# Decay factors of the gated linear-attention units as multiplied block factors, values one unit later, attention banks by head

## The chip, the cores and the metric

One core of a Trainium2 chip runs the whole program. The metric is the time on the device in microseconds, from the first to the last instruction with what lies around them. TensorE (PE) multiplies matrices into PSUM, VectorE (DVE) and ScalarE (ACT) work element by element, GpSimd (POOL) takes a few jobs, SyncE (SP) issues DMAs.

## What is computed

The reference runs a first block (feed-forward, recurrence, long convolution, feed-forward) and then a second block of two layers. The change touches the token mixing in the two layers of the second block alone. Layer 0 mixes 768 tokens (512 and 256 of context), layer 1 only outputs the 512, with the context's keys. The gated linear attention has four heads of 64, two directions, and per channel decays; two heads lie on the 128 partitions, so that there are four units, u = 0 to 3: tile u % 2 of the heads, backward for u >= 2.

```python
def step(state, inp):
    qc, kc, vc, gc = inp
    b = jnp.cumsum(gc.astype(jnp.float32), axis=2)
    b_last = b[:, :, -1:, :]
    new_state = (jnp.exp(b_last[:, :, 0, :])[..., None] * state
                 + jnp.einsum('bhsk,bhsv->bhkv', kc * jnp.exp(b_last - b), vc))
    ...
    diff = jnp.where(lower_tri, b[:, :, :, None, :] - b[:, :, None, :, :], -jnp.inf)
    a = jnp.einsum('bhtk,bhsk,bhtsk->bhts', qc, kc, jnp.exp(diff))
    o = (jnp.einsum('bhts,bhsv->bhtv', a, vc)
         + jnp.einsum('bhtk,bhkv->bhtv', qc * jnp.exp(b), state))
```

The log gate is `log_sigmoid(lr @ w_gate + b_gate) / 16`. Beside it stands window attention: eight query heads over two key heads, blocks of 128 queries against up to three local blocks and two of context, with a sink.

## The kernel before

Stages follow each other (`STAGES`); each engine has its own instruction list, written out by hand, and waits on semaphores that a `Tally` counts. Activations lie channel-major: 128 channels on the partitions, tokens along the free dimension. A weight tile of 128 by 1024 arrives by DMA, ScalarE rounds it into a high part (`split_tile`, L541), the rest is the low part, made in the second block's mixing by GpSimd (L3070); a projection is three products per tile (L444, L490), in eight steps of 128 rows.

`pe_gla` (L2401) is the mixing stage. After the projections of values, queries, keys and output gates the four units run in order 0, 1, 2, 3. A unit cuts the tokens into chunks of 128, and the lower triangle of a chunk into seven levels of blocks of 64, 32, ..., 1 tokens (`LEVELS`): at a level with blocks of b, queries in every second block meet keys in the block beside it. For that VectorE takes the prefix sum of the log gates (`dve_cum`, L1283), subtracts the value at each block's seam (`dve_seam`, L1312), ScalarE exponentiates each half (`act_level`, L1209), and VectorE multiplies one half by keys and the other by queries (`dve_make_z`, L1426): the tile Z of the level. TensorE multiplies Z with itself (L1166) into one of two PSUM places (`mslot`); VectorE copies the result under a mask into P (L1457), or for blocks of 64 and 32 ScalarE copies it block by block (`act_put`, L1276). Z has two buffers.

Each unit begins with keys times decay, transposed (L1073), copied by ScalarE (L1264), multiplied with the values into states (L1151), copied by ScalarE (L1239) and chained by VectorE (L1473). It ends with P times values plus states times queries (L1181, L1184), which VectorE adds to `oacc` (L1490). Between the levels TensorE runs steps of projection tiles (`pe_between`): one tile in unit 0, two in each other unit, with 768 columns or 512 (layer 1, but for the last unit). After the last unit's values comes one more projection tile, then `pe_head_norm` (L1493), which waits for ScalarE's squares of `oacc` (L1504), sums them, runs a projection tile and spreads the result.

`pe_attention` (L2695) walks over pairs of heads for each block of queries: scores (L2734), VectorE adds a mask and takes the smallest negated score (`top`, L2900), ScalarE exponentiates (L2812), TensorE transposes the probabilities by blocks (L2751), ScalarE copies them (L2819), TensorE multiplies with the values (L2771), and spreads the inverse sums (L2765), which VectorE made as 128 equal columns (L2910). VectorE scales (L2919, L2921). The transposes use both banks of one PSUM slot (up to 640 columns), the value products the two banks of the other in turn.

Of the kernel before, what the change touches and what calls it, by code (L numbers as in the profile page):

```python
# [17 lines left out]
ALU = mybir.AluOpType  # L18
# [7 lines left out]
P = 128  # L26
# [11 lines left out]
LEVELS = (64, 32, 16, 8, 4, 2, 1)  # L38
BLOCK_LEVELS = (0, 1)
# [99 lines left out]
def build(nc, ins, out):  # L139
# [4 lines left out]
    with ExitStack() as ctx:  # L144
# [123 lines left out]
        u2, end2 = unit_space("u2", 0, NT, 2)  # L268
        assert end2 <= 9216, end2
# [23 lines left out]
        rsum = at("rsum", [2, 2, HD], A["xx_hi"] + 4 * 648 + 4 * 640 + 2 * NT)  # L293
# [116 lines left out]
        pt_ready = semaphore("pt_ready")  # L410
        ao_done = semaphore("ao_done")
# [7 lines left out]
        own_ready = semaphore("own_ready")  # L419
        k_stored = [semaphore(f"k_stored{s}") for s in range(5)]  # L420
# [719 lines left out]
        def pe_gated_unit(pe, tally, U, vt, toks, ktok_ready, between, head, gate):  # L1140

            nch = toks // CH
            bw = U["bw"]
            order = chunk_order(bw)

            pe.wait_ge(*ktok_ready)
# [3 lines left out]
            for n_, c in enumerate(order[:5]):  # L1150
                last = pe.matmul(m[:, n_ * P:(n_ + 1) * P], U["ktok"][:, c * P:(c + 1) * P], vt(c),  # L1151
                                 start=True, stop=True)
            last.then_inc(misc_done, 1)
            tally.passed("misc_done")
            for li in range(len(LEVELS)):
                pe.wait_ge(z_ready, tally.next("z_ready", 2))
                Z = U["Z"][:, li % 2, :]
                queries = halves(Z, LEVELS[li])
                place = tally.place("misc_done")
                pe.wait_ge(misc_free[place], tally.free("misc_done"))  # L1160
                m = mslot(place)
                per = HD // LEVELS[li]
                for c in range(nch):
                    for j in range(2):
                        r = slice(j * HD, (j + 1) * HD)
                        last = pe.matmul(m[:, j * NX + c * HD:j * NX + (c + 1) * HD], Z[r, c * CH:(c + 1) * CH],  # L1166
                                         queries[r, c * per:(c + 1) * per, 0 if bw else 1, :], start=True, stop=True)
                last.then_inc(misc_done, 1)
                tally.passed("misc_done")
                between(li)  # L1170
# [61 lines left out]
        def act_gated_unit(act, tally, U, toks, scale, clear, between):  # L1232
# [13 lines left out]
            for li in range(len(LEVELS)):  # L1246
                if li > 1:
                    act_level(act, tally, U, li, toks, scale)
# [2211 lines left out]
```

## Time and profile before

| | us |
|---|---|
| median of the runs | 3402.01 (3397.83 to 3402.61, 3 runs) |
| profiled execution | 3400.77 |
| its span | 3398.7 |
| TensorE busy | 3254.5 (96%) |
| VectorE busy | 1983.8 (58%) |
| ScalarE busy | 1161.1 (34%) |

Busy time is the sum of an engine's instructions; TensorE's ends are modelled, since its instructions are pipelined. The page cuts the span into 40 slices and gives the granted TensorE clock of each in tenths of full speed. The stages that the change touches lie in slices 21 to 24 (layer 0) and 33 to 36 (layer 1). A timeline row has start, duration, engine, line, operation, output and inputs with shapes, count, and in brackets the idle time ahead of it and what ended that.

### The profile page before, as it was taken

The page shows a single profiled execution, that of the slowest core. Times are in us where ns is not written, and L with a number is a line of the kernel's source. Part 1 is how long each engine was busy: PE and PEld are TensorE (multiplying, and loading weights), DVE is VectorE, ACT ScalarE, POOL GpSimd, SP SyncE. Part 2 cuts the span into 40 slices and gives each one's busy share as a digit, 9 for nine tenths or more (in the row PEclk, how much of TensorE's full clock was granted, in tenths as well). Part 3 has the DMA queues.
Part 4 walks back from the last instruction along what each step waited for, and adds up shares of the span by engine and source line. Part 5 has one row for each costly group of instructions (what it writes and reads, how often), then busy time and mean ns, then how long its engine had stood idle before and what let it go on. Part 6 is the DMA issues. An engine that isn't in the chain of part 4 may idle for free.

```text
span 3398.7 us, 48978 instructions
## 1 busy us (share of the span) xinstructions
PE 3254.5 (96%) x18352; PEld 2842.9 (84%) x18352; DVE 1983.8 (58%) x2880; ACT 1161.1 (34%) x1627; POOL 167.0 (5%) x78
## 2 busy tenths in 40 slices
PE   6999999999999999999899999999999989999998
PEld 3899999888788878888688768999999767678887
DVE  7664442748866668884469685553433467843334
ACT  3421212345541233223435373212212344633222
POOL 7100000000000000000111100000000121000000
PEclk8999999999999999999989999999999989999999
DMA  7333331321132334552120201333322211122222
GB/s 263 128 135 113 126 134 62 136 74 39 34 104 78 101 124 178 193 198 95 63 75 32 81 14 62 124 136 112 141 93 67 85 44 43 46 75 99 93 93 98
DMA packets 102046, 339.10 MB, mean 100 GB/s; under 512 B 10408, under 2 KB 21544, under 8 KB 100489
## 3 DMA queue, kind: packets, MB, share of 16 engines
q1 hardware_dynamic: 83276, 300.96, 25.3%
q10 hardware_dynamic: 18620, 36.11, 3.0%
q8 instruction: 99, 1.62, 0.2%
q14 instruction: 51, 0.41, 0.0%
HBM read 322.88 MB, written 14.16 MB: 99 GB/s over the span
## 4 chain that ended last, share of the span: by engine, by line
PE 82%; DVE 11%; ACT 4%; issue 2%; POOL 1%; DMA 1%; ACTq 0%; DVEq 0%; POOLq 0%; SPq 0%
PE ps L444 64%; PE ps L490 5%; PE ps L474 1%; PE ps L1166 1%; PE ps L2751 1%; PE ps L2186 1%; PE ps L2734 1%; PE ps L1114 1%; PE ps L2771 1%; DVE u_ex L1312 1%; PE ps L2173 1%; DVE u_Z L1426 1%; ACT wr_hi L541 1%; POOL ed L1749 1%; DVE wr_lo L551 1%
## 5 line engine op out<-in xcount | busy, mean ns | idle before, releaser
L541 ACT ACTIVATE wr_hi<-raw 128x1024 fp32r<-128x1024 f32 x388 | 411.8, 1061 | 573.0 <-PE ps L444 514.2
L551 DVE TENSOR_TENSOR wr_lo<-raw,wr_hi 128x1024 fp32r<-128x1024 f32 x348 | 426.1, 1225 | 88.6 <-ACT wr_hi L541 58.4
L969 DVE TENSOR_TENSOR ff_raw<-ps,ff_gate 128x768 f32<-128x768 f32 (+1 forms) x88 | 72.6, 824 | 574.4 <-PE ps L444 570.9
L444 PE MATMUL ps<-xx_hi,wr_hi 128*128 128x512 f32 x992 | 390.8, 394 | 1.7 <-ACT ff_gate L918 1.6
L444 PE MATMUL ps<-xx_hi,wr_lo 128*128 128x512 f32 x992 | 388.1, 391 | 0.0
L444 PE MATMUL ps<-xx_lo,wr_hi 128*128 128x512 f32 x992 | 388.0, 391 | 0.0
L444 PE MATMUL ps<-xa_hi,wr_hi 128*128 128x384 f32 x1344 | 341.1, 334 | 0.4 <-ACT ff_gate L918 0.4
L444 PE MATMUL ps<-xa_hi,wr_lo 128*128 128x384 f32 x1344 | 341.0, 334 | 0.0
L444 PE MATMUL ps<-xa_lo,wr_hi 128*128 128x384 f32 x1344 | 340.9, 334 | 0.0
L599 DVE CUSTOM_DVE_ANT_0 ps<-raw,cb 128x1024 f32<-128x1024 f32 x240 | 295.3, 1230 | 51.3 <-DMA raw<-in_mod_stream 31.8
L444 PE MATMUL ps<-hid_hi,wr_hi 128*128 128x384 f32 (+1 forms) x1056 | 316.2, 353 | 3.8 <-DVE H L1033 2.1
L444 PE MATMUL ps<-hid_lo,wr_hi 128*128 128x384 f32 (+1 forms) x1056 | 315.6, 352 | 0.0
L444 PE MATMUL ps<-hid_hi,wr_lo 128*128 128x384 f32 (+1 forms) x1056 | 315.5, 352 | 0.0
L444 PEld LDWEIGHTS ps<-xa_hi,wr_hi 128*128 128x128 f32 x1344 | 242.5, 188 | 0.9 <-issue 0.9
L444 PEld LDWEIGHTS ps<-xa_hi,wr_lo 128*128 128x128 f32 x1344 | 242.6, 188 | 0.0
L444 PEld LDWEIGHTS ps<-xa_lo,wr_hi 128*128 128x128 f32 x1344 | 242.6, 188 | 0.0
L925 ACT ACTIVATE hid_hi<-ff_raw 128x768 f32 (+1 forms) x88 | 65.2, 741 | 510.0 <-DVE ff_raw L969 509.9
L3070 POOL TENSOR_TENSOR wr_lo<-raw,wr_hi 128x1024 fp32r<-128x1024 f32 x40 | 96.6, 2417 | 2717.5 <-ACT wr_hi L541 2717.5
L444 PEld LDWEIGHTS ps<-xx_hi,wr_hi 128*128 128x128 f32 x992 | 187.0, 188 | 42.8 <-issue 3.8
L444 PEld LDWEIGHTS ps<-xx_hi,wr_lo 128*128 128x128 f32 x992 | 186.8, 188 | 40.2
L444 PEld LDWEIGHTS ps<-xx_lo,wr_hi 128*128 128x128 f32 x992 | 186.9, 188 | 39.0 <-issue 0.2
L444 PEld LDWEIGHTS ps<-hid_hi,wr_hi 128*128 128x128 f32 x1056 | 193.1, 188 | 19.8 <-DVE hid_lo L976 2.6
(441 smaller groups left out, 5369.3 us busy)
## 6 DMA issues: line engine op xcount, KB each, us to landing
raw<-in_stream SPq DMA_DIRECT2D x392, 512.0 KB, 3.5
raw<-in_mod_stream SPq DMA_DIRECT2D x160, 512.0 KB, 4.5
hyena_k<-fst ACTq DMA_DIRECT2D x18, 256.0 KB, 4.8
hK<-hyena_k ACTq DMA_DIRECT2D x4, 1152.0 KB, 6.4
h_kept<-H ACTq DMA_DIRECT2D x2, 2048.0 KB, 9.5
cb<-in_cb ACTq DMA_DIRECT2D x3, 1024.0 KB, 6.3
H<-in_h ACTq DMA_DIRECT2D x1, 3072.0 KB, 12.9
h_kept<-H ACTq DMA_DIRECT2D x1, 3072.0 KB, 11.8
```

Source lines behind the costliest of these rows:

```text
L444: last = pe.matmul(gslot(slot)[:, col:col + n], w, rhs[part], start=(bi == 0 and pi == 0), stop=(bi == len(blocks) - 1 and pi == 2))
L474: last = pe.matmul(gslot(slots[t])[:, col:col + n], w, rhs[part], start=(k == 0 and pi == 0), stop=(k == steps - 1 and pi == 2))
L490: last = pe.matmul(gslot(slot)[:, col:col + n], w, rhs[part], start=(k == 0 and pi == 0), stop=(k == KC - 1 and pi == 2))
L541: act.activation(wr_hi[:, s, :], raw[:, s % RAW, :], ACT.Copy).then_inc(tile_hi, 1)
L551: dve.tensor_tensor(wr_lo[:, s, :], raw[:, s % RAW, :], wr_hi[:, s, :], ALU.subtract).then_inc(tile_lo, 1)
L599: ins = dve.tensor_tensor_reduce(out=product, in0=tile, in1=factors[:, v, :], scale=1.0, scalar=0.0, op0=ALU.mult, op1=ALU.add, accum_out= ...
L925: act.activation(hid[0][:, bass.ds(i * 2 + q, 1), 0:n], ff_raw[:, q:q + 1, 0:n], ACT.Copy).then_inc(hhi_ready, 1)
L969: dve.tensor_tensor(parts(ff_raw[:, q, :], with_ctx), gparts(slot, with_ctx), parts(ff_gate[:, q, :], with_ctx), ALU.mult).then_inc(slot_f ...
L1114: last = pe.matmul(m[:, j * NX + c * HD:j * NX + (c + 1) * HD], Z[r, c * CH:(c + 1) * CH], queries[r, c * per:(c + 1) * per, 0 if bw else ...
L1166: last = pe.matmul(m[:, j * NX + c * HD:j * NX + (c + 1) * HD], Z[r, c * CH:(c + 1) * CH], queries[r, c * per:(c + 1) * per, 0 if bw else ...
L1312: dve.tensor_tensor(x, cum, a, ALU.subtract).then_inc(ex_in, 1)
L3070: nc.gpsimd.tensor_tensor(wr_lo[:, s, :], raw[:, s % RAW, :], wr_hi[:, s, :], ALU.subtract).then_inc(tile_lo, 1)
```

## The change

In the gated units, decay factors are no longer exponentials of differences of prefix sums. A tree of adds makes the sum of log gates of every block of 2, 4, ..., 128 tokens (`dve_gated_tree`), two exponentials turn all of them into factors (`act_gated_factors`), and the levels run from 1 to 64: the level's matmuls read keys K and queries Q, and then `dve_gated_widen` multiplies one half of K by the neighbouring block's factor, and the other half of Q by its neighbour's, in place, which makes them right for the next level. After the last level K are keys decayed to the chunk's end and Q are queries decayed from its start, so both serve the states and the values. These (`pe_gated_turn`, `pe_gated_states`, `pe_gated_values`) run one unit later, after levels 0, 2 and 4 of the next unit, and for the last unit around the projection tile that stood behind it. P gets two buffers, both cleared once ahead of the units; T, K and Q two each; Z, the exponentials, `cum` and `dec` go. The units run in order 0, 2, 1, 3. Gates and log gates keep their operations, at other places.

In attention, the transposes of a head use one bank per head of the pair; the fifth block of 128 goes into a third bank, from which VectorE copies it for both heads (`copy_fifths`), ScalarE copying four blocks at most. All value products share the fourth bank, and wait for the scaling of the pair before. The inverse of the sums is taken for two columns, and spread by reading the column again in the matmul's weight.

```diff
+        def pe_gated_level(pe, tally, U, pos):
+            li = len(LEVELS) - 1 - pos
+            if pos == 0:
+                pe.wait_ge(query_ready, tally.next("query_ready"))
+            else:
+                pe.wait_ge(level_ready, tally.next("level_ready", 2))
+            if pos == 1:
+                pe.wait_ge(other_ready, tally.next("other_ready"))
+            keys = U["K"] if pos else U["k"]
...
+        def act_gated_factors(act, tally, U):
+            act.wait_ge(tree_ready, tally.next("tree_ready"))
+            for a, b in ((0, NT), (NT, 2 * NT - NT // CH)):
+                act.activation(U["T"][:, a:b], U["T"][:, a:b], ACT.Exp, scale=1.0 / 16.0).then_inc(factor_ready, 1)
+            act.wait_ge(factor_ready, tally.next("factor_ready", 2))
...
+        def dve_gated_tree(dve, tally, U):
+            for b in (1, 2, 4, 8, 16, 32, 64):
+                pairs = factors(U, b).rearrange("p (n h) -> p n h", h=2)
+                ins = dve.tensor_tensor(factors(U, 2 * b), pairs[:, :, 0], pairs[:, :, 1], ALU.add)
...
+        def dve_gated_widen(dve, tally, U, pos):
+            b, key, toks = LEVELS[len(LEVELS) - 1 - pos], U["key"], U["toks"]
+            keys = halves(U["K"] if pos else U["k"], b)[:, :, key, :]
+            queries = halves(U["Q"][:, 0:toks], b)[:, :, 1 - key, :]
+            both = factors(U, b).rearrange("p (n h) -> p n h", h=2)
...
+            dve.tensor_tensor(halves(U["K"], b)[:, :, key, :], keys,
+                              both[:, :, 1 - key:2 - key].broadcast_to([P, NT // (2 * b), b]), ALU.mult).then_inc(level_ready, 1)
+            dve.tensor_tensor(queries, queries,
+                              both[:, 0:toks // (2 * b), key:key + 1].broadcast_to([P, toks // (2 * b), b]), ALU.mult
+                ).then_inc(level_ready, 1)
+            dve.wait_ge(level_ready, tally.next("level_ready", 2))
...
+            before = None
+            for i in range(4):
+                U = gated_unit(i, toks)
+                kinds = (with_ctx or i == 3,) * (1 if i == 0 else 2)
+                if i < 3:
+                    pe_gate(pe, tally, GATED_ORDER[i + 1])
+                for pos in range(len(LEVELS)):
+                    pe_gated_level(pe, tally, U, pos)
+                    pe_between(pe, tally, kinds, pos)
+                    if before is not None and pos == 0:
+                        turned = pe_gated_turn(pe, tally, before, keys_ready)
+                    elif before is not None and pos == 2:
+                        pe_gated_states(pe, tally, before, turned)
+                    elif before is not None and pos == 4:
+                        pe_gated_values(pe, tally, before)
+                before, keys_ready = U, tally.next("level_ready", 2)
+            turned = pe_gated_turn(pe, tally, before, keys_ready)
+            for k in range(KC):
+                if k == 4:
+                    pe_gated_states(pe, tally, before, turned)
+                pe_x_step(pe, tally, k, with_ctx)
+            pe_gated_values(pe, tally, before)
             pe_head_norm(pe, tally, 2, toks, 2, blk[:, :], hsq2,
                          lambda: pe_x_tiles(pe, tally, 1, with_ctx))
...
+                for pos in range(len(LEVELS)):
+                    ms, done, read = tally.take("misc_done"), tally.now("misc_done"), tally.read("misc_done")
+                    dve.wait_ge(misc_done, done)
+                    dve_gated_widen(dve, tally, U, pos)
+                    if len(LEVELS) - 1 - pos not in BLOCK_LEVELS:
+                        dve_gated_put(dve, tally, U, pos, ms, read)
...
+                    elif before is not None and pos == 3:
+                        dve_gated_states(dve, tally, before, *freed)
+                    if after is not None and pos == 2:
+                        log_gate(after)
+                    elif after is not None and pos == 3:
+                        dve_gated_tree(dve, tally, after)
+                    if before is not None and pos == 4:
+                        sum_values(before)
+                    if after is not None and pos == 5:
+                        dve_gated_queries(dve, tally, after)
...
             def values(p):
                 qb = items[2 * p][2]
-                bank = heads[:, p % 2 * NX:(p % 2 + 1) * NX]
                 pe.wait_ge(inv_sums, tally.next("inv_sums"))
-                if p == 1:
-                    pe.wait_ge(rope_done, rotated + 3)
-                if p >= 2:
-                    pe.wait_ge(ao_ready, scaled + p - 1)
+                pe.wait_ge(pt_ready, copied + 2 * p + 2)
+                if p == 0:
+                    pe.wait_ge(late_read, tally.next("late_read"))
+                else:
+                    pe.wait_ge(ao_ready, scaled + p)
+                if fifths_to(items, p + 1):
+                    pe.wait_ge(fifth_ready, fifths + fifths_to(items, p + 1))
...
+            def copy_fifths(p):
+                if len(key_blocks(items[2 * p][2])) > 4:
+                    dve.wait_ge(fifth_done, tally.next("fifth_done", 2))
+                    dve.tensor_copy(pT[:, 2 * p % 4:2 * p % 4 + 2, 4 * P:5 * P],
+                                    fifth[:, 0:2 * P].rearrange("p (s t) -> p s t", s=2)).then_inc(fifth_ready, 1)
...
-                dve.reciprocal(rsum[:, p % 2, :, :], small[:, total:total + 2].unsqueeze(2).broadcast_to([P, 2, HD])
-                               ).then_inc(inv_sums, 1)
+                dve.reciprocal(rsum[:, p % 2, :], small[:, total:total + 2]).then_inc(inv_sums, 1)
```

## Rows read from the trace of the kernel before

**Rows 1.** The page: engines' busy time, and the granted clock by slices.
```profile
PE 3254.5 (96%) x18352; PEld 2842.9 (84%) x18352; DVE 1983.8 (58%) x2880; ACT 1161.1 (34%) x1627; POOL 167.0 (5%) x78
...
PEclk8999999999999999999989999999999989999999
```

**Rows 2.** Busy time by stretches, PE, PEld, DVE, ACT, POOL, clock: gated stages, attention.
```profile
1741.28:1904.70 163.42, 153.86 (x1313) 130.21 (x1311) 133.80 (x163) 70.00 (x113) 19.69 (x8) 0.90 0.09 30
2745.29:2882.30 137.01, 124.29 (x896) 97.68 (x894) 110.32 (x158) 61.32 (x115) 19.10 (x8) 0.85 0.10 33
1939.77:2030.71 90.94, 80.92 (x788) 56.91 (x787) 77.03 (x181) 68.82 (x149) 2.36 (x1) 1.00 0.11 42
2907.66:2975.17 67.51, 62.53 (x628) 45.75 (x627) 56.23 (x126) 52.22 (x101) 2.35 (x1) 1.00 0.14 48
```

**Rows 3.** Busy time by stretches: two of five at half clock, and their sum.
```profile
1752.74:1779.50 26.76, 26.76 (x158) 22.78 (x158) 18.88 (x22) 7.54 (x15) 0.00 (x0) 0.50 0.02 7
...
2756.24:2776.20 19.96, 19.96 (x112) 15.34 (x114) 15.54 (x23) 6.02 (x15) 0.00 (x0) 0.50 0.03 12
...
sum 73.93, PE 73.92 PEld 60.02 DVE 56.83 ACT 17.43 POOL 0.00; mean PE 14.78 PEld 12.00 DVE 11.37 ACT 3.48 POOL 0.00
```

**Rows 4.** Waits of PE over the span: total us, times, longest.
```profile
PE ps L1166 <- DVE u_Z L1426: 19.5, 11, 4.3
...
PE ps L2734 <- DVE small L2900: 7.3, 10, 1.4
```

**Rows 5.** Timeline of PE, level matmuls (start, us), layers 0 and 1.
```profile
1744.83 1.55 PE L1166 MATMUL ps<-u_Z 64*128 64x64 f32 x24
...
1747.57 1.55 PE L1166 MATMUL ps<-u_Z 64*128 64x64 f32 x24
...
1752.74 2.83 PE L1166 MATMUL ps<-u_Z 64*128 64x64 f32 x24 [2.38 <-DVE u_Z L1426]
...
1789.86 1.55 PE L1166 MATMUL ps<-u_Z 64*128 64x64 f32 x24
...
1793.63 1.56 PE L1166 MATMUL ps<-u_Z 64*128 64x64 f32 x24
...
1843.40 1.56 PE L1166 MATMUL ps<-u_Z 64*128 64x64 f32 x24 [0.95 <-DVE u_Z L1426]
...
2781.12 1.11 PE L1166 MATMUL ps<-u_Z 64*128 64x64 f32 x16
2783.74 1.11 PE L1166 MATMUL ps<-u_Z 64*128 64x64 f32 x16
...
2823.80 1.97 PE L1166 MATMUL ps<-u_Z 64*128 64x64 f32 x16 [2.08 <-DVE u_Z L1426]
```

**Rows 6.** Timeline of DVE in the units of layer 0, and state steps.
```profile
1795.10 0.95 DVE L1312 TENSOR_TENSOR u_ex<-u_cum 128x768 f32<-128x768 f32 x1
...
1799.92 1.76 DVE L1296 TENSOR_TENSOR_SCAN u_ktok<-reset,u_eq 128x768 f32<-128x768 f32 x1
...
1804.75 1.61 DVE L1426 TENSOR_TENSOR u_Z<-u_ex,gk 128x384 f32<-128x384 f32 x1
...
1812.32 1.90 DVE L1457 COPY_PREDICATED u_P<-masks,ps 128x768 f32<-128x768 uint8 x1 [1.75 <-PE ps L1166]
...
1842.80 0.55 DVE L1426 TENSOR_TENSOR u_Z<-u_ex,gk 128x384 f32<-128x384 f32 x1
1843.27 0.97 DVE L1457 COPY_PREDICATED u_P<-masks,ps 128x768 f32<-128x768 uint8 x1
...
2849.14 1.51 DVE L1473 SCALAR_TENSOR_TENSOR u_S<-u_S,dec 128x128 f32<-128x128 f32 x4 [0.64 <-ACT u_S L1239]
```

**Rows 7.** Timeline of POOL in the same unit.
```profile
1803.37 2.56 POOL L3070 TENSOR_TENSOR wr_lo<-raw,wr_hi 128x1024 fp32r<-128x1024 f32 x1 [11.83 <-ACT wr_hi L541]
```

**Rows 8.** Timeline of ACT ahead of the head norm, layer 0.
```profile
1897.18 1.73 ACT L1504 ACTIVATE hsq<-oacc 128x768 f32<-128x768 f32 x2 [1.76 <-DVE oacc L1490]
```

**Rows 9.** DVE's groups by line in attention, layer 0 (busy us, mean ns).
```profile
L2910 DVE RECIPROCAL rsum<-small 128x128 f32<-128x128 f32 x24 | 22.9, 953 | 1.3 <-ACT pr L2812 0.5
```

More of the change, by code:

```diff
@@ L1138, in pe_unit, with gated_unit, factors @@
             return ktok_next
[L1140 to L1146, printed above, removed]
+        def gated_unit(i, toks):
+            u = GATED_ORDER[i]
+            bw, t = u >= 2, u % 2
+            return {"u": u, "t": t, "bw": bw, "key": 1 if bw else 0, "toks": toks, "nch": toks // CH,
+                    "order": chunk_order(bw), "T": gT[i % 2], "K": gK[i % 2], "Q": gQ[i % 2],
+                    "q": gq[:, t, :], "k": gk[:, t, :], "P": gP[i % 2][:, 0:2 * toks].rearrange("p (j t) -> p j t", j=2)}
+        def factors(U, b):
+            first = 2 * NT - 2 * NT // b
+            return U["T"][:, first:first + NT // b]
+        def pe_gated_level(pe, tally, U, pos):
[7 more added lines that the diff above has]
+            keys = U["K"] if pos else U["k"]
+            queries = halves(U["Q"][:, 0:U["toks"]], LEVELS[li])
             place = tally.place("misc_done")
@@ L1149, in pe_gated_unit, with pe_gated_turn @@
             m = mslot(place)
-            for n_, c in enumerate(order[:5]):
-                last = pe.matmul(m[:, n_ * P:(n_ + 1) * P], U["ktok"][:, c * P:(c + 1) * P], vt(c),
-                                 start=True, stop=True)
+            per = HD // LEVELS[li]
+            for c in range(U["nch"]):
+                for j in range(2):
+                    r = slice(j * HD, (j + 1) * HD)
+                    last = pe.matmul(m[:, j * NX + c * HD:j * NX + (c + 1) * HD], keys[r, c * CH:(c + 1) * CH],
+                                     queries[r, c * per:(c + 1) * per, 1 - U["key"], :], start=True, stop=True)
             last.then_inc(misc_done, 1)
             tally.passed("misc_done")
[L1155 to L1170, printed above, removed]
-            pe.wait_ge(misc_free[tally.place("misc_done", 1)], tally.read("misc_done"))
+        def pe_gated_turn(pe, tally, U, keys_ready):
+            pe.wait_ge(level_ready, keys_ready)
             place = tally.place("misc_done")
@@ L1486, in dve_gated_sum, with dve_gated_states @@
+        def dve_gated_states(dve, tally, U, freed, read):
+            dve.wait_ge(freed, read)
+            total = factors(U, CH)
+            for n_, c in enumerate(U["order"][1:5]):
+                dve.scalar_tensor_tensor(out=gS[:, n_ + 2, :], in0=gS[:, n_ + 1, :], scalar=total[:, c:c + 1],
+                                         in1=gS[:, n_ + 2, :], op0=ALU.mult, op1=ALU.add).then_inc(s_step, 1)
+                dve.wait_ge(s_step, tally.next("s_step"))
         def dve_gated_sum(dve, tally, oacc, toks):
@@ L2488, in act_gla @@
             tally.passed("misc_done", 2)
-            act_decays(act, tally, unit(u2, 0, 2, 2, toks), 1.0 / 16.0)
-            act_gated_head(act, tally, unit(u2, 0, 2, 2, toks), toks, 1.0 / 16.0)
-            gate = tally.take("misc_done"), tally.read("misc_done")
+            act_gated_factors(act, tally, gated_unit(0, toks))
+            act_gated_other(act, tally, gated_unit(0, toks))
             act.wait_ge(h2_stored, 16 * (layer + 1))
```

360 lines of the change are left out of this document (176 added, 184 removed).

## The prediction

> **What bounds the kernel now.** I read the page's engine table and its clock row first: TensorE is busy 96% of the span, so time can only be won where it idles or where its clock is down, and both are concentrated in a few of the forty slices [rows 1]. Next I asked for the busy time of the stretches that the diff touches. From the first transpose of unit 0 to the head norm the gated stage takes 163.42 us in layer 0 and 137.01 in layer 1, with TensorE busy 153.86 and 124.29; the two attention stretches take 90.94 and 67.51, with 80.92 and 62.53 busy [rows 2]. Idle time is thus 9.6 + 12.7 us in the gated stages and 10.0 + 5.0 in attention.
>
> A busy TensorE is not yet a fast one: five stretches inside the gated stages, 73.93 us together, ran at a granted clock of about 0.50, the lower level of 1.2 GHz [rows 3]. The same work at 2.4 GHz takes half, so 37.0 us more are to be had. The gated stages therefore hold at most 22.3 + 37.0 = 59.3 us, attention 15.0.
>
> The list of waits says who makes TensorE idle: the products Z of VectorE (L1426) first, in attention the score reductions (L2900) [rows 4]. In the timeline the clock falls after such a wait: a wait of 2.38 us is followed by level matmuls of 2.83 instead of 1.55 us, one of 2.08 us by 1.97 instead of 1.11, while one of 0.95 us is followed by 1.56, full speed [rows 5]. VectorE itself is busy 133.80 of 163.42 us and 110.32 of 137.01 [rows 2], in a strict order, so Z waits for whatever VectorE does ahead of it. VectorE's queue is the bound of the gated stages; projection tiles between the levels only cover part of it.
>
> **The change part by part.** *TensorE's work stays.* Per unit there are still 6 transposes, 5 state products, 7 levels, the value products, a gate and the same projection steps, only in another order; attention has the same transposes and products. I cost this at nothing; a reordered small group costs at most a handover, 0.1 us (estimated below).
>
> *VectorE's work shrinks.* Layer 0, one unit, before: seven seams at 0.95, fourteen halves of Z at 0.55 (the next operation starts 0.47 after a half does, so two take 1.03), five masked copies, three at 0.97 and the two narrow ones at 1.90, a scan of 1.76 with one or two subtractions like a seam, key and query products like a seam, state steps 1.51, gate, log gate and sum some 1.0 each: 30 to 31 us [rows 6]. Afterwards seams, scan, key product and the per-pair clear are gone. A tree of seven adds over 384, 192, ... 6 columns comes in. No row shows the small ones; the nearest are a 384-column operation at 0.55 and a state step of 128 columns at 0.38, so the tree lies between 1.1 (halving all the way) and 2.8 (0.55, then six times 0.38); I take 2.0, between the two, since a step waits for the one before as the state steps do. The widening takes the place of Z with the same shapes; that its factor is repeated along a block costs nothing, since the seam reads its anchor in that way at 0.95 per 768 columns, the same as plain products. Sum: 2.0 + 7.2 + 6.8 + 1.5 + 3.0 + 0.95 = 21.5 us per unit, some 9.5 less; in layer 1 some 8 less. ScalarE loses fourteen half exponentials per unit and gets two of 768 columns; at 70.00 busy of 163.42 us [rows 2] it bounds nothing before or after.
>
> *The levels become a chain.* This is the price. Before, Z of level n+1 could be made while TensorE was at level n, from two buffers. Now VectorE widens keys and queries in place, so it waits for the level's matmuls to end, and TensorE waits for both halves of the widening. A level's round is matmuls, two half products, next matmuls. In layer 0 the level is 1.5 us and two projection steps with it make a pitch of 3.77; in layer 1 1.05 and 2.62 [rows 5]. So the steps cover 2.3 and 1.6 us, and the widening with two handovers of 0.1 (estimate: a Z that ended at 1843.35 let a level start at 1843.40 [rows 5, 6]) needs 1.2 in layer 0 and, with 256 query columns, 1.05 in layer 1: covered. Behind the widening VectorE holds the masked copy (1.9 or 1.0), log gate, tree, states and sum. I followed one inner unit of layer 0: worst is position 3, where copy, states and tree (1.0 + 1.5 + 2.0) follow the widening; the next widening then ends 6.7 us after level 3, while TensorE has three steps, a level and two steps ahead, 3.3 + 1.5 + 2.3 = 7.1, and the value products behind them. No stall. In layer 1 the same place gives 5.4 against 2.4 + 1.05 + 1.6 = 5.0 and the value products: none either. I put 0.5 us per inner unit for small misses, both layers, and 1 us where the convolution joins in the last unit.
>
> *The first unit has one step per level.* Its cover is 1.2 us in layer 0 (pitch 2.74 less 1.5 [rows 5]) and about 0.8 in layer 1, while VectorE needs 2.9 (widening and narrow masked copy) at the first two positions and more at the tree. Following it position by position I get 2.5 us of stalls in layer 0, none above 1.3, and 2.6 in layer 1. Into the same unit falls a weight tile's low part on GpSimd.
>
> *GpSimd against VectorE.* A half of Z took 1.61 instead of 0.55 us when it met such an operation: it ended with the rest of it [rows 6, 7]. There are eight of these per layer in the stretch [rows 2]. By the Trainium skill (SBUF — State Buffer, Who interferes with whom) a VectorE instruction with two SBUF inputs contends with a GpSimd instruction that reads SBUF, and the later one blocks in full; every widening has two such inputs, and now stands in a chain. The trace agrees for Z, with 1.61. In an inner unit the blocked time falls to places with 2 us of cover or more, and I cost it inside the 0.5. In the first unit of layer 1 my schedule puts it on the widening of position 2, with a wait of 2.2 us: by the waits above that takes the clock down, and I add 3.5 us for some 7 us of work at half speed.
>
> *The end.* The last unit's values now come after the last projection tile that stood behind them. Nothing covers the sum into oacc (like a seam) and ScalarE's two squares (1.73 [rows 8]) ahead of the head norm's token sums: 0.1 + 0.95 + 0.1 + 1.73 + 0.1 = 3.0 us in layer 0, about 2.2 in layer 1. Both are above 2 us, and I add 3 us each for the clock.
>
> *Attention.* The reciprocal of 128 columns, 24 of 0.95 us in layer 0 [rows 9], becomes one of two columns; VectorE gains 0.8 us per pair and pays a copy of 256 columns (0.4, estimate from the 0.55 of 384) in pairs with five key blocks. Transposes get a bank per head, so a turn no longer waits for the copy of the turn before. Against that the value products have one bank instead of two, and wait for the scaling of the pair before. VectorE now has time for it: I take half of the 15.0 us, rounded to 8; bounds are a loss of 5 (40 pairs, each 0.13 us late) and a gain of 13.
>
> **The sum.** Layer 0 keeps 2.5 + 1.0 + 1.0 + 3.0 + 3.0 = 10.5 us of idle and slow time, layer 1 4.8 (2.6 and 2.2) + 3.5 + 1.0 + 0.7 + 2.2 + 3.0 = 15.2. Of 59.3 us 33.6 are won, with attention 41.6. The profiled execution took 3400.77 us (its span is 3398.7), so 3359.2; the median of the runs, 3402.01, lies 1.2 above it: 3360.
>
> **The rivals.** *A, the chain is smooth:* no clock loss is left. Then 9.5 us come on top, with 2 more from attention: 3348. For it: waits of 0.95 did no harm; against: the two waits at the ends have no cover at all.
>
> *B, the clock keeps falling:* the first units run slow in both layers as now, and the inner units miss now and then. For it: now both first units ran their last five levels at 0.50 until their values, 26.76 and 19.96 us [rows 3], so a thin mix of steps seems not to bring the clock back. Price: 10 us in layer 0, 4 more in layer 1, and some 5 for inner units: 3379.
>
> *C, GpSimd blocks the chain:* if each of the sixteen operations of the two stretches meets a widening as it met that Z, and no step covers it, it costs half of its 2.4 us on average, 19 us together: 3360 + 19 = 3379, about B's time; it shows as waits of TensorE on a widening that lasts over 1 us. Against it: the masked copies that stand between keep to 0.97 and 1.90 in the rows, so many blocks hit nothing urgent.
>
> *D, slower:* the handshake turns TensorE's work thin everywhere, so that every unit loses the clock once or twice and runs mostly at 1.2 GHz. The gated stages' work is 163.42 + 137.01 - 59.3 = 241 us. Each us of that work at half speed costs one us more, so the kernel is slower than now by 0.2% once 48 us of it more than forecast run so, 96 us of time at 1.2 GHz against the 73.93 of now. That needs a wait above 2 us in nearly every unit. Its price with half of the work at half speed is 120 us, less the 9.5 that the forecast holds already: 3360 + 110 = 3470. Against it stands the cover of 1.6 to 2.3 us per level.
>
> *E, nothing changes:* VectorE wasn't the bound, or attention's single bank gives back what the stages win. The waits on Z speak against it. It would leave 3402.
>
> **How the numbers follow.** Forecast 45%, A 20%, B and C together 26%, E 4%, D 5%. The range for eight in ten takes in the forecast, A, B and C. The bounds of attention (13 us won or 5 lost, against 8) and of the tree (8 units by 0.9 us either way, mostly under cover) widen it by some 10 us below A and 7 above B: 3338 to 3386. C beyond 3386, E and D are left out. Differences below 0.2%, 6.8 us, can't be told from none. Faster 0.91, same 0.04 (E), slower 0.05 (D).
>
> **What would show it.** In the profile after: VectorE's busy time in the gated stretches down by a third; TensorE's waits on the widening lines below 1 us each except in first units; a wait of 3 and 2 us ahead of the head norm's sums; the clock row at full level in most of the stage; no reciprocal above 0.2 us in attention, and TensorE waiting there for less than half as long. I am wrong if the level matmuls last 2.83 and 1.97 us in inner units, if a widening lasts longer than a half of Z, or if TensorE waits in attention for the scaling.

## The result, and the profile after

The changed kernel takes 3379.9 us in the median (3376.0 to 3384.2, 4 runs) against 3401.5 for the kernel before on the same chip: a ratio of 0.994, 95% interval 0.9928 to 0.9952. The forecast was 3360. So the change is faster by 0.6%, clear of noise, with about half of the gain that was forecast: 21.5 us instead of 42. The profiled execution took 3382.3 us (span 3380.4), 18.5 less than the one of before.

The two traces are set side by side between events that both have: the products of the own pairs (L2420, before L2397) to the first rotation of attention (L2742, before L2688) for the gated stage, first scores to first product of the output projection for attention. Columns are those of [rows 2]. Of before, the two gated stages in these bounds (attention stands in [rows 2]):

```profile
1730.34:1918.40 188.06, 178.50 (x1486) 151.38 (x1484) 142.05 (x173) 81.25 (x130) 25.10 (x11) 0.91 0.10 32
2738.02:2891.56 153.54, 140.74 (x993) 110.61 (x993) 116.34 (x165) 70.90 (x130) 24.33 (x12) 0.87 0.13 42
```

Of after, the gated stages and the attention stretches:

```profile
1727.96:1914.11 186.15, 176.20 (x1486) 150.20 (x1484) 108.25 (x154) 55.34 (x74) 25.62 (x11) 0.92 0.10 32
2731.46:2873.50 142.04, 133.52 (x994) 105.62 (x992) 90.73 (x146) 51.24 (x74) 25.26 (x12) 0.90 0.14 45
1935.98:2024.01 88.03, 80.36 (x787) 57.05 (x787) 61.57 (x189) 67.11 (x149) 2.36 (x1) 1.00 0.11 44
2889.53:2955.92 66.39, 62.33 (x628) 45.80 (x627) 47.14 (x134) 50.50 (x101) 2.35 (x1) 1.00 0.14 49
```

VectorE lost a quarter of its busy time, 142.05 to 108.25 and 116.34 to 90.73 us, but layer 0's stage is only 1.9 us shorter, layer 1's 11.5, attention 2.9 and 1.1. The granted clock, 0.92 and 0.90, says where the time still is. The stretches of after at half clock:

```profile
1758.46:1775.26 16.80, 16.80 (x78) 13.03 (x77) 5.89 (x9) 1.77 (x3) 0.00 (x0) 0.50 0.00 0
1789.21:1792.64 3.43, 3.43 (x13) 2.94 (x12) 3.22 (x8) 0.00 (x0) 0.00 (x0) 0.51 0.01 2
1895.48:1905.20 9.72, 9.72 (x38) 9.04 (x39) 0.25 (x1) 3.65 (x5) 2.35 (x1) 0.50 0.34 108
2749.11:2772.10 22.99, 22.99 (x107) 16.74 (x108) 12.45 (x24) 3.46 (x6) 0.00 (x0) 0.50 0.07 23
2864.20:2867.80 3.60, 3.60 (x11) 2.82 (x11) 0.00 (x0) 2.00 (x4) 1.98 (x1) 0.53 0.45 135
sum 56.54, PE 56.54 PEld 44.58 DVE 21.80 ACT 10.88 POOL 4.34; mean PE 11.31 PEld 8.92 DVE 4.36 ACT 2.18 POOL 0.87
```

TensorE is busy through all 56.54 us, as it was through the 73.93 of before [rows 3], and half of that is lost: 28.3 us instead of 37.0. Two of the five stretches are the first units of the two layers, two begin behind the wait ahead of the head norm. Idle time is length less busy time: 9.95 + 8.52 us in the gated stages (before 9.56 + 12.80), 7.67 + 4.06 in attention (before 10.02 + 4.98). So the 17.4 us that the four stretches lost are 8.7 of clock, 3.9 of idle in the gated stages, 3.3 of idle in attention, and 1.5 of somewhat shorter products.

TensorE's waits of after, over the span (compare [rows 4]):

```profile
PE ps L2792 <- DVE small L2968: 8.5, 12, 1.1
PE ps L1181 <- DVE gP L1497: 7.5, 9, 1.7
PE ps L1181 <- DVE gQ L1484: 5.7, 8, 2.4
PE ps L639 <- ACT hsq L1527: 5.2, 2, 2.9
```

The 19.5 us on Z have become 5.7 on the widening, 5.2 ahead of the head norm, and 7.5 on the masked copy, which the forecast did not have. Attention's wait on the score reductions did not shrink (7.3 to 8.5 us); what went are the waits on ScalarE's copies of the probabilities, in layer 0 before:

```profile
PE ps L2751 <- ACT pT L2819: 3.5, 10, 0.8
```

The timeline of TensorE around these waits:

```profile
1756.97 1.55 PE L1181 MATMUL ps<-gQ,gK 64*128 64x64 f32 x24 [1.42 <-DVE gQ L1484]
...
1760.68 2.83 PE L1181 MATMUL ps<-gQ,gK 64*128 64x64 f32 x24
...
1895.48 5.28 PE L639 MATMUL ps<-blk,hsq 128*128 128x2 f32 x24 [2.93 <-ACT hsq L1527]
...
2749.11 1.98 PE L1181 MATMUL ps<-gQ,gK 64*128 64x64 f32 x16 [2.40 <-DVE gQ L1484]
...
2788.53 1.11 PE L1181 MATMUL ps<-gQ,gK 64*128 64x64 f32 x16 [1.46 <-DVE gP L1497]
```

In layer 1's first unit a wait of 2.40 us is followed at once by levels at half speed (1.98 instead of 1.11). In layer 0's the level behind a wait of 1.42 still ran at full speed, and the clock fell at its end. In the units with two steps per level a wait of 1.46 did no harm in this trace (in b4's 3 us at half clock stood behind the same one), while one of 1.03 (at 1787.01 in layer 0) had 3.4 us at half clock behind it. VectorE and GpSimd say what made these waits:

```profile
1753.74 2.12 DVE L1459 TENSOR_TENSOR gT<-gT 128x384 f32<-128x384 f32 x7
1755.89 0.56 DVE L1482 TENSOR_TENSOR gK<-gK,gT 128x384 f32<-128x384 f32 x1
...
2745.95 2.36 POOL L3144 TENSOR_TENSOR wr_lo<-raw,wr_hi 128x1024 fp32r<-128x1024 f32 x1 [10.06 <-ACT wr_hi L551]
...
2746.29 2.42 DVE L1482 TENSOR_TENSOR gK<-gK,gT 128x384 f32<-128x384 f32 x1 [0.30 <-DVE gP L1497]
...
2784.58 2.12 DVE L1459 TENSOR_TENSOR gT<-gT 128x384 f32<-128x384 f32 x7
...
2787.67 0.72 DVE L1497 COPY_PREDICATED gP<-masks,ps 128x512 f32<-128x512 uint8 x1
```

The 1.42 is the tree, which stands ahead of the next widening; the 2.40 is a widening that lasted 2.42 instead of 0.56 against GpSimd's low part. The 1.46 is a PSUM place: turn, states and values each take one of the two places between two levels, so the level behind them waits for the masked copy of the level just before, and that copy stood behind the tree.

### The profile page after: what moved, and what is told of

It is laid out like the page before. It is cut to its first block, busy times and chain, and to the rows that moved or that the text cites. A ratio compares the mean times of both kernels' runs of the same rounds, so it can differ in the third digit from the quotient of the medians.

```text
span 3380.4 us, 48858 instructions
## 1 busy us (share of the span) xinstructions
PE 3242.7 (96%) x18352; PEld 2834.3 (84%) x18352; DVE 1900.3 (56%) x2868; ACT 1112.1 (33%) x1515; POOL 168.7 (5%) x78
## 4 chain that ended last, share of the span: by engine, by line
PE 83%; DVE 10%; ACT 3%; issue 2%; POOL 1%; DMA 1%; ACTq 0%; DVEq 0%; POOLq 0%; SPq 0%
PE ps L454 64%; PE ps L500 6%; PE ps L1181 2%; PE ps L484 2%; PE ps L2209 1%; PE ps L2792 1%; PE ps L1124 1%; PE ps L2818 1%; PE ps L2841 1%; PE ps L2196 1%; DVE gP L1497 1%; POOL ed L1772 1%; DVE wr_lo L561 1%; POOL folded L1779 1%; ACT wr_hi L551 1%
## 6 DMA issues: line engine op xcount, KB each, us to landing
h_kept<-H ACTq DMA_DIRECT2D x1, 3072.0 KB, 11.5
```

## The experiments

Each kernel is the changed one with the edit shown, unless it says otherwise. Where a stretch is named, it has the bounds above.

**More cover in the first units (a1).**

```diff
-            pe_x_tiles(pe, tally, 1, with_ctx)          # ahead of the units
+            for k in range(KC // 2):
+                pe_x_step(pe, tally, k, with_ctx)
...
-                kinds = (with_ctx or i == 3,) * (1 if i == 0 else 2)
+                kinds = (with_ctx or i == 3,) * 2        # unit 0 begins at step 4 of 16
```

VectorE's clears move ahead of the sums of the own pairs, so that unit 0's queries stand right behind these sums. ScalarE reads unit 0's tile behind level 5 instead of level 1, and GpSimd's operation in unit 0 comes later with it.

> The changed kernel with more cover in the first unit of each layer: of the projection tile that ran whole ahead of unit 0 only four of eight steps stay there, the other four go between the levels (1.7 steps per level instead of 1.1). Theory, the clock falls because waits in the first unit are not covered: the half-clock stretches in the first units (17.5 and 24 us long in the changed kernel, 8.7 and 12 us lost) go to under 5 us each, idle falls by some 4 us: 3380 - 24 = about 3356. Rival, the small level matmuls themselves take the clock down, whatever stands between: the half-clock stretches stay, only idle goes: about 3376. Rival, the waits of layer 1 come from GpSimd alone and its 2.40 us wait stays: layer 0 gains 10, layer 1 nothing: 3370.

3364.9 us (ratio 0.9896, 0.988 to 0.9913). The gated stages:

```profile
1730.52:1905.14 174.62, 166.93 (x1486) 142.83 (x1485) 105.76 (x151) 55.37 (x74) 26.02 (x11) 0.97 0.11 34
2722.21:2854.16 131.95, 124.86 (x993) 99.70 (x992) 87.45 (x143) 51.25 (x74) 25.28 (x12) 0.97 0.15 49
```

They are 11.5 and 10.1 us shorter, and the long half-clock stretches of the first units are gone; what is left is the one behind each head norm and one of 3.5 us. The theory holds, though not to its 3356. In layer 1 two things changed at once: GpSimd's operation now meets the widening behind the last level (2.01 us at 2745.56, with no wait behind it), and the largest wait left in the unit is the tree's 1.11. So a1 alone does not tell cover from block there; a3 below takes the block away and leaves the cover as it was. The short stretch is worth a look; the products ahead of it in the timeline, and its window:

```profile
1763.71 1.55 PE L2409 MATMUL ps<-lr,gatew 32*128 32x512 f32 x4
1765.19 1.56 PE L1181 MATMUL ps<-gQ,gk 64*128 64x64 f32 x24
```

```profile
1766.90:1770.40 3.50, 3.50 (x12) 2.96 (x12) 2.87 (x3) 0.00 (x0) 0.00 (x0) 0.51 0.00 0
```

TensorE had not been idle since a wait of 0.34 us eleven us earlier; what stood ahead was a gate product on 32 rows and a level on 64. The same fall, at the first step behind this pair and with no wait in the ten us before, stands in seven other traces: in units 1 or 2 of a2, b1, b3 and d1, and for 7 us in unit 0 of b2, c1 and c2, so more cover alone does not keep the clock there.

**The tail (a2).**

```diff
-                if k == 4:
+                if k == 2:
                     pe_gated_states(pe, tally, before, turned)
+                if k == 5:
+                    pe_gated_values(pe, tally, before)
                 pe_x_step(pe, tally, k, with_ctx)
-            pe_gated_values(pe, tally, before)
```

> The changed kernel with the last unit's states after step 2 and its values after step 5 of the tail's projection tile (instead of step 4 and after the tile), so that three steps stand ahead of the head norm's sums. Theory, the uncovered wait is both the idle time and the reason of the slow clock behind it: the waits of 2.93 and 2.24 us go to under 0.7 and the slow stretches behind them (10.9 and 4 us) vanish: 3380 - 4.5 - 7.5 = 3368. Rival, the clock falls there for the thin value products ahead of the wait: only the idle goes, 3375. Rival, the wait moves ahead of the values (states not done yet): 3379.

3370.7 us (0.9921, 0.9899 to 0.9944). The head norm's sums now start without a wait in layer 0, at full speed; in layer 1 0.58 us stand ahead of the values instead:

```profile
1887.52 2.73 PE L639 MATMUL ps<-blk,hsq 128*128 128x2 f32 x24
...
2840.43 0.45 PE L1221 MATMUL ps<-gP,vtok 128*64 128x128 f32 x4 [0.58 <-DVE gS L1505]
```

Both half-clock stretches behind the head norm went with the waits, so wait and clock were one loss (the value products moved with the wait, so a2 does not part these two). The first units kept their half clock, 9.9 and 16.6 us. The four runs lie far apart, 3362.6 to 3382.8, and the trace is of the fastest.

**GpSimd's share (a3).**

```diff
-  nc.gpsimd.tensor_tensor(wr_lo[:, s, :], raw[:, s % RAW, :], wr_hi[:, s, :], ...
+  nc.gpsimd.tensor_tensor(wr_lo[:, s, 0:8], raw[:, s % RAW, 0:8], wr_hi[:, s, 0:8], ...
```

> The changed kernel with GpSimd's low part of the mixing stages' weight tiles cut to 8 of 1024 columns (the rest of the low part is left out, so the projections' third product reads stale numbers). Theory, GpSimd blocks the widening chain (C), and the 2.40 us wait that it makes in the first unit of layer 1 takes the clock down there: waits of 2.40, 1.03 and 0.97 go, and layer 1's 24 us at half clock too: 3380 - 4.4 - 12 = 3364, with layer 0's first unit as slow as now. Rival, contention only makes the waits and layer 1's first unit loses its clock anyway: 3376. Rival, the waits come from VectorE's own queue: 3380.

3372.5 us (0.9914, 0.9897 to 0.9931). The waits of 2.40, 1.03 and 0.97 us are gone. In layer 1's first unit the tree now makes the largest wait, 1.80, and the clock still fell behind it, for 7.0 us instead of 23. So the wait that took the clock down was GpSimd's, but without it the tree's does so too, later in the unit. GpSimd's blocks are worth some 8 us of the kernel, less than half of the 19 that rival C gave them, and they do not explain layer 0, whose first unit was at half clock for 17 us as before.

**The thin mix without waits, and with one (b3, d1).** In b3, which has a3's edit too, unit 0 has nearly nothing on VectorE but the widening: its masked copies and unit 1's tree are left out. d1 is b3 with GpSimd's operation whole again.

```diff
+            if U["u"] == 0:                              # in dve_gated_put
+                dve.tensor_copy(U["P"][:, 0, 0:8], mslot(ms)[:, 0:8]).then_inc(misc_free[ms], 1)
...
+                return
...
-                        dve_gated_tree(dve, tally, after)
+                        if i: dve_gated_tree(dve, tally, after)
+                        else: dve.tensor_copy(after["T"][:, NT:2 * NT - NT // CH], after["T"][:, 0:NT - NT // CH])
```

> The changed kernel with GpSimd's low part cut to 8 columns, and in unit 0 of each layer the masked copies cut to 8 columns and unit 1's tree replaced by one copy (all this is left out of the computation), so that VectorE is early and TensorE waits nowhere over 0.3 us in the first unit, while its mix stays one step per level. Theory, waits take the clock down: no half-clock stretch in the first units. Rival, the thin mix alone does: stretches of 10 us or more stay there. In between, light products count beside waits: a short stretch, under 8 us.

> b3 with GpSimd's low part whole again; the masked copies of unit 0 and unit 1's tree in it stay left out. In b3 no wait above 0.54 us and no half-clock stretch were in the first unit of layer 1. Here GpSimd's 2.4 us meet a widening there once. Theory, such a wait takes the clock down and the thin mix keeps it there: a wait of 1 to 2.4 us and behind it half clock for 10 to 25 us, gated stage of layer 1 longer than b3's 128.33 by 1 to 2 us of wait, the later units' waits behind GpSimd (some 2 us in all) and 5 to 12 us of clock: 136 to 144. Rival, the clock falls for the later waits or for chance: no stretch in the first unit, 131 to 133.

b3 took 3353.5 us and d1 3376.1, one run each. In layer 0 b3's first unit had no wait and no half clock. Layer 1's first unit in b3: its largest wait, and the unit as a window (clock 1.00):

```profile
2735.98 1.11 PE L1181 MATMUL ps<-gQ,gK 64*128 64x64 f32 x16 [0.54 <-DVE gQ L1484]
```

```profile
2726.90:2744.30 17.40, 16.00 (x141) 11.41 (x140) 10.33 (x23) 7.65 (x11) 0.48 (x1) 1.00 0.09 32
```

The same unit in d1: GpSimd, the widening that met it, the level behind, and the half-clock stretch:

```profile
2739.85 2.62 POOL L3152 TENSOR_TENSOR wr_lo<-raw,wr_hi 128x1024 fp32r<-128x1024 f32 x1 [10.06 <-ACT wr_hi L551]
2740.19 2.57 DVE L1484 TENSOR_TENSOR gQ<-gQ,gT 128x256 f32<-128x256 f32 x1
...
2742.81 1.97 PE L1181 MATMUL ps<-gQ,gK 64*128 64x64 f32 x16 [2.31 <-DVE gQ L1484]
```

```profile
2742.81:2765.90 23.09, 23.09 (x107) 16.84 (x108) 9.49 (x18) 3.47 (x6) 0.00 (x0) 0.50 0.07 23
```

One blocked widening in the first unit is the only thing of note that differs there, and it costs 2.31 us of wait and 11.5 of clock. The gated stage of layer 1 went from 128.33 to 141.94 us, inside the theory's 136 to 144 (later waits behind GpSimd are in that too). In all five traces with a wait of 2.3 to 2.4 us at this place (the changed kernel twice, a2, b4, d1) the clock fell at once.

A mix of one step per level kept a full clock that it had, and in no trace did it get back one that it had lost: the clock of a first unit came back only where two steps stood in a row, at the unit's end (a2, and a3 in layer 1) or in the next unit (the others). In layer 0 d1 had a wait of 0.95 us in that unit and no fall. Two steps per level are no safeguard either. In the last unit of layer 0 a wait of 1.7 us on the masked copy recurs in most traces; behind it TensorE lost no clock in the changed kernel's first trace, 3.5 us in c4 (the changed kernel's second trace, below), and in d1:

```profile
1861.50:1875.50 14.00, 14.00 (x71) 12.03 (x69) 7.66 (x14) 1.77 (x3) 0.00 (x0) 0.51 0.00 1
```

**The changed kernel once more (c4).**

> The changed kernel once more, unaltered, for a second trace of it: the same instructions stood at full clock in layer 0's first unit in b4 (waits 0.19, 0.69, 0.27, 1.40) and at half clock for 17.5 us in the changed kernel's trace (0.18, 0.69, 0.26, 1.42). If the fall there is left to chance, the waits repeat within 0.1 us and the half-clock stretches differ by several us; if b4's attention had to do with it, the stretches of 17.5 and 24 us repeat.

3379.1 us. Layer 1 repeated (wait 2.40, half clock for 24 us). Layer 0 did not: behind the same wait its first unit stayed at full speed,

```profile
1761.32 1.56 PE L1181 MATMUL ps<-gQ,gK 64*128 64x64 f32 x24 [1.41 <-DVE gQ L1484]
1764.07 1.56 PE L1181 MATMUL ps<-gQ,gK 64*128 64x64 f32 x24
```

and that stage took 178.50 us instead of 186.15; the whole kernel took 3.2 us less, so that other stages were longer. Of the four traces with this unit unaltered (the changed kernel twice, a2, b4) the clock fell there in two, in layer 1's first unit in all four. The first trace, on which the expectations of a1 to b1 were worked out, was thus 7.7 us worse in layer 0 than this one. What decides between the two is open.

**Both ends covered (b1), and the gate apart (b2).** b1 has the edits of a1 and a2; b2 moves a step of the tile between gate and level 0 in units 1 to 3:

```diff
+                if i:
+                    pe_x_step(pe, tally, 0, kinds[0])    # behind pe_gate, ahead of level 0
```

> The changed kernel with both edits of a1 and a2 (more cover in the first units, states and values ahead of the tail's last steps). If the two losses are separate, the gains add up: of 18.5 us idle and 28.4 us of clock loss in the two gated stages some 9.6 and 2 should be left: 3380 - 35 = 3345. If the clock that is won at one place falls at the next one instead, about 3358.

> b1 with one step of the projection tile moved between a unit's gate product and its first level in units 1 to 3. In a1 a half-clock stretch of 3.5 us began at the first step behind a gate product and a level that followed each other, 1.55 + 1.56 us with no idle time near. Theory, light products lower the clock as idle time does: this stretch goes, 1.75 us less than b1, 3343. Rival, it had another cause: same as b1, or 1 to 2 us more, since the tile's first step is asked for earlier.

b1 takes 3357.4 us (0.9868, 0.9852 to 0.9885), faster than both kernels. Its gated stages:

```profile
1736.08:1905.82 169.74, 165.20 (x1486) 141.39 (x1484) 105.68 (x151) 55.38 (x74) 26.09 (x11) 0.98 0.11 35
2722.64:2849.99 127.35, 121.93 (x993) 96.98 (x992) 87.45 (x143) 51.25 (x74) 25.36 (x12) 1.00 0.15 51
```

No half clock is left in layer 1 and 7 us of it in layer 0, half behind a gate product and a level, half behind a wait of 1.68 in the last unit. Against c4 the stages lost 8.8 and 14.7 us, and the time 21.7; the 35 us that I expected were counted from the worse trace. b2 is slower, 3367.7 (0.9898, 0.9881 to 0.9914): a step taken from between the levels leaves waits of 1.0, 1.6 and 2.9 us there. The cover of an inner unit has no step to spare. On the gate itself b2's trace fits the theory: the fall stands behind unit 0's pair of gate and level, which the edit left,

```profile
1742.36 1.56 PE L1181 MATMUL ps<-gQ,gk 64*128 64x64 f32 x24
1743.84 0.61 PE L500 MATMUL ps<-xx_hi,wr_hi 128*128 128x512 f32 x1
```

and behind neither of the two that it parted in layer 0. Over the traces of the changed kernel and its variants the clock fell behind 8 of 32 such pairs that began at full clock in layer 0, behind none in layer 1, where the level is shorter (1.11 us), and behind none of the 14 first levels in layer 0 that had a step right ahead of them.

**GpSimd in halves (c2).** b1 with two operations of 512 columns instead of one of 1024.

> b1 with GpSimd's low part made in two operations of 512 columns instead of one of 1024. Theory, an operation of VectorE waits for the whole GpSimd operation that it meets: blocks last 1.2 us instead of 2.4, waits of 1.12, 0.91 and 1.04 us that stand behind them fall under 0.4: 3357 - 3 = 3354. Rival, VectorE meets both halves: no change, 3357, or 1 to 2 us more.

3356.7 us (0.9871, 0.9855 to 0.9887), the same as b1. The rival was right: both halves of a widening met one,

```profile
1776.86 2.85 POOL L3147 TENSOR_TENSOR wr_lo<-raw,wr_hi 128x512 fp32r<-128x512 f32 x2 [13.08 <-ACT wr_hi L551]
1777.02 1.54 DVE L1482 TENSOR_TENSOR gK<-gK,gT 128x384 f32<-128x384 f32 x1 [0.86 <-PE ps L1181]
1778.49 1.63 DVE L1484 TENSOR_TENSOR gQ<-gQ,gT 128x384 f32<-128x384 f32 x1
```

and the wait of 1.1 us in layer 1's first unit, which I had put down to GpSimd, is the tree's.

**Attention alone (a4), and its two halves apart (b4, c1).** a4 is the kernel before with the new attention. b4 is the changed kernel with the reciprocal of 128 columns again; c1 is b1 with the old banks and the reciprocal of two columns.

```diff
-                dve.reciprocal(rsum[:, p % 2, :], small[:, total:total + 2]).then_inc(inv_sums, 1)
+                dve.reciprocal(rsum[:, p % 2, :, :], small[:, total:total + 2].unsqueeze(2).broadcast_to([P, 2, HD])
+                               ).then_inc(inv_sums, 1)   # b4
```

> The kernel before with the attention part of the change alone (banks per head, reciprocal of two columns). From the two traces the attention stretches lost 2.9 and 1.1 us (idle 10.07 to 7.77 and 5.05 to 4.09): 3401 - 4 = 3397. The prediction on record had 8 us: 3393. Rival, the single bank for the values gives the gain back: 3401.

> The changed kernel with the reciprocal of 128 equal columns again in attention (banks per head stay). The prediction on record gave the reciprocal most of attention's gain: the stretch of 88.03 us in layer 0 would grow by 3 us or more and that of 66.39 by 2. The traces say that the waits on the copies of the probabilities (3.5 us) went and those on the score reductions (5.2 to 6.0 us) stayed: then the stretches stay within 1 us of 88.03 and 66.39.

> b1 with attention as in the kernel before (transposes over both banks of one slot, values in two banks in turn, ScalarE copying all five blocks), but the reciprocal of two columns. With the wide reciprocal the new banks had stretches of 94.26 and 69.84 us, the old ones 90.94 and 67.51, so the new banks seem to cost 3.3 and 2.3 and the narrow reciprocal to save 6.2 and 3.5. If these add up, the old banks with the narrow reciprocal have 84.7 and 64.1 us, and the kernel takes 3357 - 5.5 = 3352. Rival, the reciprocal was only late with the new banks, where the values wait for the scaling behind it: the stretches are 88 to 91 and 66 to 67.5, and the time 3357 to 3361.

a4: 3394.3 us (0.9982, 0.9972 to 0.9991), stretches 88.03 and 66.61 as in the changed kernel. Its 6 us are more than the 3.8 that the stretches lost: in its trace the gated stage of layer 1, which a4 leaves as it was, is 3.5 us shorter too, at a clock of 0.90 instead of 0.87. So the time alone would allow the 8 us that were forecast, and the stretches do not. b4 took 3388.7 us (one run), and c1 3357.4 (0.9869, 0.9852 to 0.9885), the same as b1. The two attention stretches of b4, TensorE's waits in its first one, and the two stretches of c1:

```profile
1929.01:2023.27 94.26, 81.64 (x787) 58.22 (x787) 80.46 (x189) 67.14 (x149) 2.36 (x1) 0.98 0.11 41
2892.31:2962.15 69.84, 62.16 (x627) 45.69 (x626) 59.71 (x134) 50.49 (x101) 2.35 (x1) 1.00 0.13 47
```

```profile
PE ps L2815 <- DVE pT L2977: 2.9, 4, 1.0
PE ps L2834 <- DVE pT L2977: 2.0, 3, 0.7
PE ps L2834 <- DVE ao L2995: 1.0, 1, 1.0
```

```profile
1924.55:2014.59 90.04, 80.91 (x787) 56.90 (x787) 58.21 (x182) 68.81 (x149) 2.36 (x1) 1.00 0.11 43
2866.66:2933.33 66.67, 62.48 (x627) 45.72 (x626) 43.70 (x126) 52.20 (x101) 2.35 (x1) 1.00 0.14 49
```

My expectation of b4 from the traces was wrong, and so was that of c1 by adding up; its rival was right. With narrow reciprocal and new banks layer 0's stretch takes 88.01 to 88.12 us in eleven traces, so 0.9 us is more than the scatter; the other three kinds have one trace each. In layer 0, wide reciprocal and old banks 90.94 us [rows 2], narrow with old banks 90.04, wide with new banks 94.26, narrow with new banks 88.03. Each edit alone gains 0.9 or loses 3.3, both together gain 2.9 (in layer 1: 67.51, 66.67, 69.84 and 66.39). With the new banks VectorE copies the fifth block and its scaling frees the one bank of values, so whatever stands ahead of these in its queue is now on TensorE's path: that is where the 2.9, 2.0 and 1.0 us of b4 come from. Of the 6.2 us that b4's first stretch is longer than the changed kernel's, 1.3 are TensorE's busy time, at a clock of 0.98.

## Why the prediction was half right

It named most of the right mechanisms and places, mis-sized one of them, the clock in the first units, and missed one, the wait for a PSUM place. Term by term, what the profiled execution keeps of idle and slow time in the gated stages:

| | forecast, us | measured, us |
|---|---|---|
| waits in layer 0: first unit, other units, end | 2.5, 2.0, 3.0 | 2.55, 4.47, 2.93 |
| clock in layer 0: first two units, behind the end | 0, 3.0 | 10.1, 4.9 |
| waits in layer 1: first unit, other units, end | 4.8, 1.7, 2.2 | 2.86, 3.35, 2.24 |
| clock in layer 1: first unit, behind the end | 3.5, 3.0 | 11.5, 1.8 |
| sum | 25.7 | 46.7 |
| gain of attention | 8 | 3.3 |

- *TensorE's work stays:* right. Busy time without the half of the slow stretches is 161.7 and 120.5 us before, 161.2 and 120.2 after.
- *VectorE's work shrinks:* the prices held (tree 2.12 us for 2.0, a half of the widening 0.56 and 0.55, masked copies 1.90 and 0.97), but busy time fell by a quarter, not a third. The prediction's own 9.5 and 8 us per unit are 28 and 29% of the busy time in [rows 2], so a third was not its own sum. GpSimd makes the rest: operations that it blocks count as busy, and in a3, where it hardly works, VectorE is busy for 100.49 and 80.45 us, 7.8 and 10.3 less than in the changed kernel.
- *The levels become a chain; its cover:* right for the widening. The waits in the inner units, 7.8 us instead of 3.7 (the sum has 0.7 for layer 1's last unit where the text has 1), are mostly on the masked copy, 7.5. This step failed: I followed keys and queries and not the two PSUM places, of which turn, states and values each take one. The chain from one level to the next is matmuls, widening and masked copy at those three positions.
- *The first unit:* the waits of layer 0 are as worked out (2.55 us for 2.5, though the largest is 1.42 and not under 1.3), and so is the one behind GpSimd (2.40 for 2.2). Layer 1's other waits came to 0.46 us instead of 2.6: behind the block TensorE ran at half speed and waited for nothing. **The clock is the step that failed.** I gave layer 0 none of it, because no wait was to be above 1.3, and layer 1 "some 7 us of work at half speed". The rows ahead of the prediction spoke against the second: once down, the clock had stayed down for 26.76 and 19.96 us until a first unit ended [rows 3]. I used that for rival B alone. d1 shows the price by itself, 23.1 us at half clock behind one wait of 2.31. In layer 0 a wait of 1.4 took the clock down in two traces of four; that this was one of the two is chance, and without it the stage would have been 7.7 us shorter, as in c4.
- *GpSimd:* by the Trainium skill (SBUF — State Buffer, Who interferes with whom) the later of the two blocks in full. The trace agrees, 2.57 us against an operation of 2.62 in d1. In the sum I took the fall of such a block as cheap wherever two steps stood; a3 shows that blocks in inner units do cost (1.03 and 0.97 us of wait), and c2 that halving the operation does not help, for two widenings wait in turn.
- *The end:* waits right to 0.1 us, clock 4.9 and 1.8 for 3.0 each; a2 shows that covering the wait takes both away.
- *Attention:* half of the 15.0 us rested on no row, and the reciprocal as the source of the gain was half of it. It needs the banks and the banks need it; together they gave 3.3 us of idle time, within the bounds of -5 and 13 but below 8, because the wait on the score reductions, 5.2 us in layer 0, was neither edit's.

Of the rivals B, at 3379, has the time and most of the reason: the first units run slow in layer 1 always and in layer 0 in two of four traces. C is a part of B, since GpSimd makes the wait that lets the clock fall in layer 1, though a3 shows a shorter fall there without it. The range held the time. That b1, with its two ends covered, takes 3357.4 does not confirm the forecast's 3360: it is another kernel, and comes there by other terms.

## What to carry to other kernels

Where TensorE's work is thin, price a wait not by its length but by its length and all the work until a dense stretch follows, at half speed: here 2.3 us of wait cost 11.5 more. The price is not fixed: it was 3.5 us where two steps in a row came soon behind the fall (a3), and behind layer 0's wait of 1.4 us it was nothing in two of four traces, so one trace is not enough for it. So put spare projection steps where the mix is thinnest, the first unit and the end, ahead of anything else; and when a double buffer's two places get a third user, follow the places as well as the data.

## What the runs showed of the hardware

- TensorE's clock fell with no idle time at hand, behind a product on 32 rows and one on 64 (a1, 1766.90), to 0.51 for 3.5 us, and so behind 8 of 32 such pairs in layer 0. That it was the light products is argued from this; b2's trace, with no fall behind its two parted pairs, is too small a sample, and its time was lost on other grounds.
- The same instructions with the same waits (1.41 and 1.42 us) ran at either level in different executions, a difference of 7.7 us in one stage.
- A busy TensorE stayed at 1.2 GHz for 23 us with no idle in between (2749.11 to 2772.10), through four levels with one step behind each but the last, and came back in the next unit.
